# Expert rounds: one low part behind the last product, the token rows taken over one unit sooner

## The chip, the cores and the metric

One core of a Trainium2 chip runs the whole program. The metric is the device time of one execution in microseconds; of several runs the median counts.

## What is computed

The reference is one inference step of a two-layer backbone for 128 context tokens and 256 latent tokens of width 1024. Layer 0 mixes with a gated linear recurrence and short convolutions and ends in a dense SwiGLU; layer 1 mixes with attention and ends in a top-2-of-8 expert SwiGLU. The change lies in the experts, whose reference is:

```python
def swiglu(x, wg, wu, wd):
    return (jax.nn.silu(x @ wg) * (x @ wu)) @ wd

def moe(x, w_router_l, wg, wu, wd):
    logits = (x @ w_router_l).astype(jnp.float32)
    top_v, top_i = lax.top_k(logits, TOP_K)
    gates = jax.nn.softmax(top_v, axis=-1)
    ...
    for e in range(N_EXPERTS):
        out = out + combine[..., e:e + 1] * swiglu(x, wg[e], wu[e], wd[e])
    return out
```

All data are float32; an expert has a hidden width of 2816, so its three weights hold 34.6 MB.

## The kernel before

**Rounds.** The kernel gathers the tokens of an expert into tiles of 128 rows. A round is one expert on one tile. With these inputs there are nine rounds: eight in a loop over `i` that each engine runs for itself (`one_round(i, False)`), and one behind the loop (`one_round(last, True)`). In the text, round ends are those of the eight.

**Units.** A round has 36 units (`ROUND`), each a piece of weights of 128 x 2048 numbers (1024 KB). The hidden width is cut into six blocks, five of 512 and block 5 of 256, whose units have half the size. For each block there are two units of gate, two of up (from `GU_AT[j]`) and two of down (from `DN_AT[j]`). The last units of a round are 28 to 31 (gate and up of block 5), 32 and 33 (down of block 4), 34 and 35 (down of block 5).

**Splitting.** Each product of float32 numbers is made of three matmuls, of high and low parts. For each unit SP loads the raw weights (`unit_fill`, L627 to L637), ACT copies out the high part `e_hi` (`unit_high`, L1080), DVE subtracts it from the raw piece to get the low part `e_lo` (`unit_low`, L1467), and PE multiplies (L1985 for gate and up, L1998 for down). ACT and DVE work six units (`BLOCK`) ahead of PE: at step `u` they make the parts of unit `u + 6`, at the end of a round those of the next round. Raw weights are loaded twelve units ahead, into the place that PE has given free.

**Between the units.** When the up unit of a block is done (`AFTER_UP`), ACT applies silu to the gate's sum (L1123) and DVE multiplies it with up's (L1586). PE turns the product behind the unit named in `AFTER_TURN` (L1639; for block 5 that is unit 32), ACT copies its high part to `e_h` (L1128), DVE makes its low part (L1592), and the first down unit of the block waits for that. Behind unit `TURN_NEXT` (21) PE turns the gathered token rows of the next round. At step `TAKE_NEXT` (33) ACT copies their high part to `e_x` (L1108) and DVE makes the low part (L1573), in `turned_in`; PE's next round begins with a wait for that. At step 35 ACT copies the sums out (L1139) and POOL stores them.

**Order.** Each engine works through its instructions in the order in which they are written, and waits on semaphores that count up. DVE's order in a step of the loop is: product, low part of the turned block, take-over, then the low part of a unit. The semaphores of high and low parts count units, so their order has to stay that of the units.

Of the kernel before, what the change touches and what calls it, by code (L numbers as in the profile page):

```python
# [91 lines left out]
BLOCK, E_UNIT = 6, 2048  # L92
# [7 lines left out]
ROUND = len(E_UNITS)  # L100
AFTER_UP = {GU_AT[j] + 3: j for j in range(len(E_BLOCKS))}
AFTER_TURN = {5: 0, 9: 1, 15: 2, 21: 3, 27: 4, 32: 5}
TURN_NEXT, TAKE_NEXT = 21, 33
ROUNDS_MAX = EXPERTS * TILES
LIST_ROW, LIST_N, LIST_LAST = ROUNDS_MAX, 2 * ROUNDS_MAX, 2 * ROUNDS_MAX + 1

# [29 lines left out]
def hybrid_step(nc, consts, x_prompt, x_sample, state_lru, cache_k, cache_v, c, c_ctx, norm1_g, norm2_g,  # L136
# [5 lines left out]
    with ctx:  # L142
# [272 lines left out]
        def nth(i, j):  # L415
            return i * len(E_BLOCKS) + (HIDDEN_BASE + j + 1)
# [52 lines left out]
        def raw(c):  # L469
            return e_raw[c // BLOCK % 2][:, c % BLOCK, 0:unit_size(c)]  # L470

        def low_part(c):
            return e_lo[c // BLOCK % 2][:, c % BLOCK, 0:unit_size(c)]

        def high_part(c):
            return e_hi[:, c % BLOCK, 0:unit_size(c)]
# [10 lines left out]
        def up_bank(j):  # L487
            return 4 * (j % 2) + 1
# [669 lines left out]
        def _(dve):  # L1158
# [103 lines left out]
            for m in range(LC):  # L1262
                n = item_n["x", m]
# [42 lines left out]
            for m in range(LC):  # L1306
                n = item_n["v", m]
# [132 lines left out]
            for u, (t, h) in enumerate(units):  # L1440
                n = 384 if t else P
# [22 lines left out]
            def unit_low(c, of_round):  # L1464

                dve.wait_ge(hi_ok, of_round * ROUND + (SPLIT_BASE + c + 1))
                dve.tensor_tensor(low_part(c), raw(c), high_part(c).bitcast(F32), ALU.subtract).then_inc(lo_ok, 1)  # L1467
# [100 lines left out]
            def turned_in(count):  # L1568

                dve.wait_ge(xgt_a, count)  # L1570
                for hf in range(2):
                    c_ = slice(4 * hf, 4 * hf + 4)
                    ins = dve.tensor_tensor(e_x[:, 1, c_, :], ps[:, 6 + hf, :].rearrange("p (a b) -> p a b", a=4),  # L1573
                                            e_x[:, 0, c_, :].bitcast(F32), ALU.subtract)
                ins.then_inc(xgt_d, 1)
# [3 lines left out]
            def one_round(i, is_last):  # L1579

                for u in range(ROUND):
                    if u in AFTER_UP:
                        j = AFTER_UP[u]
                        w = E_BLOCKS[j]
                        dve.wait_ge(silu_ok, nth(i, j))
                        dve.tensor_tensor(hidden_buf[:, 0:w], hidden_buf[:, 0:w], ps[:, up_bank(j), 0:w],  # L1586
                                          ALU.mult).then_inc(h_ok, 1)
                    if u in AFTER_TURN:
                        j = AFTER_TURN[u]
                        w = E_BLOCKS[j]  # L1590
                        dve.wait_ge(ht_hi, nth(i, j))
                        dve.tensor_tensor(e_h[:, 1, 0:w // P, :], ps[:, up_bank(j), 0:w].rearrange("p (f t) -> p f t", t=P),  # L1592
                                          e_h[:, 0, 0:w // P, :].bitcast(F32), ALU.subtract).then_inc(ht_ok, 1)
                    if u == TAKE_NEXT and not is_last:
                        turned_in(i + 2)
                    if u + BLOCK < ROUND or not is_last:
                        unit_low((u + BLOCK) % ROUND, i + (u + BLOCK) // ROUND)

            with dve.Fori(0, last) as i:
                one_round(i, False)  # L1600
            one_round(last, True)

            dve.wait_ge(e_used, last * ROUND + (USED_BASE + ROUND))
# [466 lines left out]
```

## Time and profile before

| | us |
|---|---|
| median of the runs | 1785.23 |
| lowest and highest of the 3 runs | 1784.22, 1790.99 |
| span of the profiled execution | 1790.6 |
| PE busy | 1668.6 |
| DVE busy | 1105.1 |
| ACT busy | 906.0 |
| POOL busy | 157.6 |

The profile is of one execution. In the timelines a row gives the start, the time from there to the end of the group, the engine, the line and what is written from what; xN says how many instructions the row joins, and in brackets stands for how long the engine was idle before it and which work ended that. PE is TensorE's matmuls, SPq the load queue. In the expert rounds the granted TensorE clock is 1.00 of full speed.

### The profile page before, as it was taken

How to read it: one execution, taken by the hardware profiler on the slowest of the kernel's cores; microseconds unless marked ns; L12 is line 12 of the kernel's file. 1: busy time of each engine (PE TensorE's matmuls, PEld its weight loads, DVE VectorE, ACT ScalarE, POOL GpSimd, SP SyncE). 2: the span in 40 equal slices, each digit the busy share in tenths (PEclk: the TensorE clock that was granted, in tenths of full speed). 3: DMA queues.
4: the chain of work that ended last, by engine and by line, in shares of the span. 5: the costliest groups of instructions: out<-in, count | busy, mean ns of one | idle time of the engine just before them, and what ended most of it. 6: DMA issues, size and time to landing. Idle time of an engine off the chain costs nothing.

```text
span 1790.6 us, 21381 instructions
## 1 busy us (share of the span) xinstructions
PE 1668.6 (93%) x7972; PEld 1307.6 (73%) x7972; DVE 1105.1 (62%) x1035; ACT 906.0 (51%) x954; POOL 157.6 (9%) x101
## 2 busy tenths in 40 slices
PE   4999988999996899998689999999999999999996
PEld 2455546888886899774678888888888888888774
DVE  1324135333324622542677989889798979797996
ACT  3251124223324222312266868777777768686863
POOL 2000000100000200000030000000000000000383
PEclk8999999999998899999589999999999999999998
DMA  9978942853233533303378999999999999999991
GB/s 351 326 254 323 334 161 83 288 196 128 64 137 83 131 104 111 114 1 113 131 276 300 392 353 394 374 366 387 355 394 347 395 347 396 346 397 346 395 366 47
DMA packets 240527, 466.01 MB, mean 260 GB/s; under 512 B 29148, under 2 KB 72376, under 8 KB 240472
## 3 DMA queue, kind: packets, MB, share of 16 engines
q1 hardware_dynamic: 227808, 435.19, 67.7%
q0 software_dynamic: 6304, 22.12, 3.4%
q10 hardware_dynamic: 6360, 7.94, 1.3%
q8 instruction: 38, 0.62, 0.1%
q14 instruction: 17, 0.14, 0.0%
HBM read 447.35 MB, written 17.86 MB: 260 GB/s over the span
## 4 chain that ended last, share of the span: by engine, by line
PE 82%; DVE 8%; issue 5%; ACT 4%; DMA 1%; SPq 0%; DVEq 0%; ACTq 0%
PE ps L1985 26%; PE ps L1998 10%; PE ps L1764 10%; PE ps L1731 6%; PE ps L1781 5%; PE ps L1639 5%; DVE e_lo L1467 3%; PE ps L1820 3%; PE ps L1747 2%; PE ps L1921 2%; PE ps L1664 2%; ACT e_hi L1080 2%; PE ps L1858 2%; PE ps L1889 1%; PE ps L1840 1%
## 5 line engine op out<-in xcount | busy, mean ns | idle before, releaser
L1467 DVE TENSOR_TENSOR e_lo<-e_raw,e_hi 128x2048 fp32r<-128x2048 f32 (+1 forms) x324 | 695.2, 2170 | 107.3 <-ACT e_hi L1080 104.3
L1080 ACT ACTIVATE e_hi<-e_raw 128x2048 fp32r<-128x2048 f32 (+1 forms) x324 | 569.2, 1771 | 129.3 <-PE ps L1985 90.1
L1985 PE MATMUL ps<-e_hi,e_x 128*128 128x512 f32 (+1 forms) x1728 | 511.3, 376 | 7.1 <-DVE e_x L1573 7.1
L1985 PEld LDWEIGHTS ps<-e_hi,e_x 128*128 128x128 f32 x1728 | 316.4, 189 | 66.9 <-issue 10.8
L1985 PE MATMUL ps<-e_lo,e_x 128*128 128x512 f32 (+1 forms) x864 | 321.4, 372 | 0.0
L1998 PE MATMUL ps<-e_hi,e_h 128*128 128x512 f32 x792 | 223.5, 393 | 0.0
L1985 PEld LDWEIGHTS ps<-e_lo,e_x 128*128 128x128 f32 x864 | 163.3, 189 | 27.2
L1764 PE MATMUL ps<-split,hi_x 128*128 128x512 f32 (+1 forms) x576 | 172.1, 383 | 4.8 <-DVE lo_x L1344 4.8
L1998 PEld LDWEIGHTS ps<-e_hi,e_h 128*128 128x128 f32 x792 | 148.8, 190 | 30.2
L1998 PE MATMUL ps<-e_lo,e_h 128*128 128x512 f32 x396 | 122.9, 392 | 0.0
L1764 PEld LDWEIGHTS ps<-split,hi_x 128*128 128x128 f32 x576 | 103.9, 191 | 24.5 <-issue 5.2
L1731 PE MATMUL ps<-hn_t,ring 128*128 128x386 f32 x320 | 110.8, 499 | 1.4 <-DVE hn_t L1211 1.4
L1764 PE MATMUL ps<-split,lo_x 128*128 128x512 f32 (+1 forms) x288 | 108.9, 378 | 0.0
L1731 PEld LDWEIGHTS ps<-hn_t,ring 128*128 128x128 f32 x320 | 59.9, 192 | 55.5 <-issue 17.1
L1998 PEld LDWEIGHTS ps<-e_lo,e_h 128*128 128x128 f32 x396 | 74.9, 189 | 15.8
L1781 PE MATMUL ps<-extra_split,h_split 128*128 128x512 f32 x264 | 78.5, 397 | 0.7 <-DVE h_split L1370 0.7
L1333 DVE TENSOR_TENSOR split<-ring,split 128x1024 fp32r<-128x1024 f32 (+1 forms) x48 | 52.1, 1130 | 41.8 <-ACT split L957 41.8
L986 ACT ACTIVATE work<-ps 128x256 f32<-128x256 f32 (+1 forms) x36 | 13.2, 367 | 112.8 <-PE ps L1764 112.8
L1128 ACT ACTIVATE e_h<-ps 128x512 fp32r<-128x512 f32 (+1 forms) x54 | 30.5, 565 | 77.5 <-PE ps L1639 77.5
L1359 DVE TENSOR_TENSOR work<-work,ps 128x256 f32<-128x256 f32 (+1 forms) x36 | 14.3, 397 | 84.5 <-ACT work L986 84.5
L754 POOL DMA_DIRECT2D y_rows<-y_out x8 | 4.6, 578 | 676.8 <-ACT y_out L1139 676.8
L1764 PEld LDWEIGHTS ps<-split,lo_x 128*128 128x128 f32 x288 | 54.7, 190 | 10.6
(279 smaller groups left out, 1919.8 us busy)
## 6 DMA issues: line engine op xcount, KB each, us to landing
e_raw<-in_moe_w_gate_dram SPq DMA_DIRECT2D x90, 1024.0 KB, 11.0
e_raw<-in_moe_w_up_dram SPq DMA_DIRECT2D x90, 1024.0 KB, 11.4
e_raw<-in_moe_w_down_dram SPq DMA_DIRECT2D x90, 1024.0 KB, 11.0
ring<-in_w_mod_dram SPq DMA_DIRECT2D x36, 1024.0 KB, 7.0
mod_extra<-in_w_mod_dram SPq DMA_DIRECT2D x12, 1024.0 KB, 7.5
ring<-in_w_qkv_dram SPq DMA_DIRECT2D x6, 2048.0 KB, 8.9
ring<-in_w_in_dram SPq DMA_DIRECT2D x5, 2048.0 KB, 12.4
ring<-in_ffn_w_gate_dram SPq DMA_DIRECT2D x10, 1024.0 KB, 7.8
```

The lines of the kernel that those rows point to most:

```text
L1080: act.activation(high_part(c), raw(c), ACT.Copy).then_inc(hi_ok, 1)
L1333: dve.tensor_tensor(low, raw, high.bitcast(F32), ALU.subtract).then_inc(lo_ok, 1)
L1467: dve.tensor_tensor(low_part(c), raw(c), high_part(c).bitcast(F32), ALU.subtract).then_inc(lo_ok, 1)
L1639: return pe.transpose(dst, src, ident[0:src.shape[0], 0:src.shape[0]])
L1664: ins = pe.matmul(ps[32 * k:32 * k + 32, 6 + b % 2, :], cond[:, n % 2 * 4 + k, :], mod_unit(n)[:, k, :], start=(n % 2 == 0), stop=(n % 2 = ...
L1731: ins = pe.matmul(ps[:, n % PB, 0:W], slab(f)[:, k, m * P:(m + 1) * P], hn_t[:, k, :], start=(k == 0), stop=(k == KC - 1))
L1747: ins = pe.matmul(ps[:, OUT_BANKS[3 * f + t], :], y_t[:, k, TOK[t]:TOK[t] + P], slab(F_OUT + f)[:, k, :], start=(i == 0), stop=(i == KC - 1))
L1764: ins = pe.matmul(ps[:, 0, 0:2 * w], xt(c_), split[:, j % 2, part, c_, 0:2 * w], start=(c_ == 0 and n == 0), stop=(c_ == KC - 1 and n == 2))
L1781: ins = pe.matmul(ps[:, 2 + 2 * k + hf, :], h_split[:, part, f, :], wt[:, f, hf * 512:(hf + 1) * 512], start=(j == 0 and f == 0 and i == 0 ...
L1820: ins = pe.matmul(ps[:, n % 6, 0:W], qk_split(n, part)[:, k, :], tokens[:, k, :], start=(k == 0 and i == 0), stop=(k == KC - 1 and i == 2))
L1985: ins = pe.matmul(out, e_x[:, xt, ci, :], wt[:, kk, :], start=(ci == 0 and m == 0), stop=(ci == KC - 1 and m == 2))
L1998: ins = pe.matmul(ps[:, 2 + hf, :], e_h[:, part, f, :], wt[:, ff, hf * 512:(hf + 1) * 512], start=(j == 0 and f == 0 and m == 0), stop=(j ...
```

## The change

On DVE, the low part that belonged to step 30 (that of the next round's unit 0) is left out there and made in step 31 behind the product of block 5, ahead of that step's own (unit 1). `TAKE_NEXT` becomes 32, on ACT and on DVE: the copies and the subtractions of the next token rows come behind the turned block 5 in step 32, ahead of that step's own high and low part. In the last round nothing is made for a round behind it, so the first edit has no instruction to move; there `TAKE_NEXT` stands on ACT for a copy of 128 x 384 (L1132) and a 1 x 1 square root behind it, which move from step 33 to step 32. No instruction is added or removed.

```diff
-TURN_NEXT, TAKE_NEXT = 21, 33
+TURN_NEXT, TAKE_NEXT, LATE_LOW = 21, 32, 30
...
                     if u == TAKE_NEXT and not is_last:
                         turned_in(i + 2)
-                    if u + BLOCK < ROUND or not is_last:
-                        unit_low((u + BLOCK) % ROUND, i + (u + BLOCK) // ROUND)
+                    if u == LATE_LOW:
+                        continue
+                    for n in (u - 1, u) if u == LATE_LOW + 1 else (u,):
+                        if n + BLOCK < ROUND or not is_last:
+                            unit_low((n + BLOCK) % ROUND, i + (n + BLOCK) // ROUND)
```

## Rows read from the trace of the kernel before

**Rows 1.** The page: its first line and part 1, busy time, share, instructions.

```profile
span 1790.6 us, 21381 instructions
...
PE 1668.6 (93%) x7972; PEld 1307.6 (73%) x7972; DVE 1105.1 (62%) x1035; ACT 906.0 (51%) x954; POOL 157.6 (9%) x101
```

**Rows 2.** Waits of PE, 902 to 1790: total us, times, longest us.

```profile
PE ps L1639 <- DVE k_sb L1586: 14.6, 11, 3.3
PE ps L1985 <- DVE e_x L1573: 7.1, 9, 3.8
```

**Rows 3.** Timeline of PE: first round's end, then the second's last stop.

```profile
991.38 0.61 PE L1998 MATMUL ps<-e_hi,e_h 128*128 128x512 f32 x2
993.12 0.44 PE L1639 MATMUL ps<-k_sb 128*128 128x128 f32 x2 [1.12 <-DVE k_sb L1586]
993.31 0.71 PE L1998 MATMUL ps<-e_hi,e_h 128*128 128x512 f32 x2
...
995.69 1.07 PE L1998 MATMUL ps<-e_hi,e_h 128*128 128x512 f32 x4
...
998.41 0.61 PE L1998 MATMUL ps<-e_hi,e_h 128*128 128x512 f32 x2
999.44 0.49 PE L1985 MATMUL ps<-e_hi,e_x 128*128 128x512 f32 x1 [0.41 <-DVE e_x L1573]
...
1095.11 0.49 PE L1985 MATMUL ps<-e_hi,e_x 128*128 128x512 f32 x1 [0.41 <-DVE e_x L1573]
```

**Rows 4.** Timeline of DVE at the first round's end.

```profile
985.97 6.76 DVE L1467 TENSOR_TENSOR e_lo<-e_raw,e_hi 128x2048 fp32r<-128x2048 f32 x4 [0.75 <-ACT e_hi L1080]
992.65 0.41 DVE L1586 TENSOR_TENSOR k_sb<-k_sb,ps 128x256 f32<-128x256 f32 x1
992.98 2.28 DVE L1467 TENSOR_TENSOR e_lo<-e_raw,e_hi 128x2048 fp32r<-128x2048 f32 x1
995.18 0.41 DVE L1592 TENSOR_TENSOR e_h<-ps,e_h 128x256 fp32r<-128x256 f32 x1
995.82 2.29 DVE L1467 TENSOR_TENSOR e_lo<-e_raw,e_hi 128x2048 fp32r<-128x2048 f32 x1 [0.22 <-ACT e_hi L1080]
998.02 1.28 DVE L1573 TENSOR_TENSOR e_x<-ps,e_x 128x512 fp32r<-128x512 f32 x2
```

**Rows 5.** Timeline of ACT at the first round's end.

```profile
984.03 5.84 ACT L1080 ACTIVATE e_hi<-e_raw 128x2048 fp32r<-128x2048 f32 x4
989.77 0.37 ACT L1123 ACTIVATE k_sb<-ps 128x256 f32<-128x256 f32 x1
...
993.59 0.39 ACT L1128 ACTIVATE e_h<-ps 128x256 fp32r<-128x256 f32 x1 [1.65 <-PE ps L1639]
...
996.42 1.09 ACT L1108 ACTIVATE e_x<-ps 128x512 fp32r<-128x512 f32 x2 [0.64 <-PE ps L1998]
```

**Rows 6.** Timeline of PE: the turn of block 4, no wait before it.

```profile
982.67 0.39 PE L1998 MATMUL ps<-e_hi,e_h 128*128 128x512 f32 x1
982.90 0.60 PE L1639 MATMUL ps<-k_sb 128*128 128x128 f32 x4
```

**Rows 7.** Timelines, second round: the first product (DVE) and its turn (PE).

```profile
1013.86 0.68 DVE L1586 TENSOR_TENSOR k_sb<-k_sb,ps 128x512 f32<-128x512 f32 x1
...
1015.89 0.60 PE L1639 MATMUL ps<-k_sb 128*128 128x128 f32 x4
```

**Rows 8.** DMA queues, 905 to 1660 us: packets, MB, share of 16 engines.

```profile
q8 instruction: 4, 0.07, 0.0%
```

**Rows 9.** A stretch: us, busy us of PE, PEld, DVE, ACT, POOL; PEclk, DMA share, GB/s.

```profile
1020.00:1040.00 20.00, 20.00 (x92) 16.54 (x91) 18.40 (x10) 14.88 (x11) 0.00 (x0) 1.00 1.04 395
```

**Rows 10.** A load: its issue, its KB and us to landing, ACT's copy of it.

```profile
1008.06 2.03 SPq L637 DMA_DIRECT2D e_raw<-in_moe_w_down_dram  x1
...
e_raw<-in_moe_w_down_dram SPq DMA_DIRECT2D x1, 1024.0 KB, 14.7
...
1024.74 1.92 ACT L1080 ACTIVATE e_hi<-e_raw 128x2048 fp32r<-128x2048 f32 x1 [0.32 <-PE ps L1998]
```

## The prediction

> **What bounds the kernel now.** I read the page first: TensorE (PE) is busy for 93% of a span of 1790.6 us [rows 1], so only PE's idle time can be won. The PE waits from the first expert round to the end come next [rows 2]: PE stood still 11 times for the product of silu and up (DVE, L1586, 14.6 us) and 9 times for the token rows (DVE, L1573, 7.1 us). Then the timeline at the end of a round. There PE stops twice [rows 3]: 1.12 us before it turns the product of the last block (after unit 32) and 0.41 us before the first matmul of the next round. The same two stops, with 1.12 and 0.41 to 0.43 us, stand at the end of each of the first eight rounds; the next round starts 95.67 us later [rows 3]. The rest of [rows 2] is the 3.79 us at the very first round and three product waits in the last round, the longest 3.3 us. The edit leaves the last round's DVE order as it is (no unit follows there), so the eight ends count.
>
> Units at that end: 28 to 31 are gate and up of block 5, 32 and 33 down of block 4, 34 and 35 down of block 5. Units 36, 37, ... are units 0, 1, ... of the next round.
>
> **What each stop costs in matmul starts.** A matmul takes 0.39 us and the next starts 0.23 us after it, so the idle figures are short by 0.16. First stop: the two matmuls from 991.38 (0.61 long) put the last start of unit 32 at 991.60. Where nothing waits, a turn starts 0.23 us after the last matmul (982.67 to 982.90) [rows 6], so this one could start at 991.83 and starts at 993.12: 1.29 us lost. Second stop: the pair from 998.41 puts unit 35's last start at 998.64; the round could follow at 998.87 and starts at 999.44: 0.57 us lost. Each restart also stretches its first matmul (0.49 for 0.39) or pair (0.71 for 0.61) [rows 3], 0.10 us more.
>
> **The low part that moves.** DVE runs units 33, 34, 35 and 36 from 985.97 for 6.76 us, to 992.73; the last of a row of 2.28 us therefore starts at 990.45. The product (992.65, 0.41 us) comes behind it, though ACT had finished silu at 989.77 + 0.37 = 990.14 [rows 4, 5]. With unit 36 put behind it, the product runs at 990.45 to 990.86. PE wants it at 991.83, so the first stop goes, with 0.9 us in hand.
>
> **Where that stall goes.** DVE's sum up to the next step is unchanged. Product to next low part is 0.33 us (992.65 to 992.98) and a low part to the step behind it 2.20 us (992.98 to 995.18) [rows 4]: product 990.45, unit 36 at 990.78, unit 37 at 992.98, low part of the turned block (L1592) at 995.18. It starts there today. Unit 37's high part has long been there, since ACT goes on after silu and next waits, from 993.59 - 1.65 = 991.94 on, for the turn [rows 5]. DVE has no gap from 985.97 to 995.59, so this step can't come earlier, and unit 34 needs it. Unit 34 is the third of the four matmuls from 995.69, 996.14 today [rows 3]; without the first stop PE is there at 994.85. It then waits for 995.59. The restart after DVE's end is 0.06 us at the product (993.06 to 993.12) and 0.14 at the token rows (998.02 + 1.28 = 999.30 to 999.44). I take 0.14, the nearer kind, where a matmul waits for its own weights: 995.73. Of 1.29 us only 0.41 is left, less 0.10 for the stretched restart. The trace should show a new wait of L1998 for L1592, some 0.7 us, eight times.
>
> **The take-over behind unit 32.** ACT: the turn ends 1.29 us earlier, so its high part (L1128, 993.59 today) starts near 992.3 and the two copies of the token rows follow at once: 992.7 to 993.8, in place of 996.42 to 997.5 [rows 5]. Unit 38's high part (some 1.95 us; two whole and two half ones take 5.84 [rows 5]) now stands behind them and ends near 995.7; unit 39's follows there, today behind 997.5, so ACT is some 1.8 us ahead. DVE: right behind L1592 come the two subtractions, 995.5 to 996.8, and only then unit 38's low part, whose high part is ready (today DVE waits 0.22 us for it [rows 4]). PE's next round wants the rows at 995.73 + 0.10 + 12 x 0.227 = 998.55: 1.7 us in hand. The second stop goes: 0.57 and its stretch of 0.10. The wait for the turned rows has nothing queued that it could block: PE turned them behind unit 21. No DMA is issued by the moved steps; SP's loads and POOL's gather follow PE's and ACT's signals.
>
> Sum for one round: 0.41 - 0.10 + 0.57 + 0.10 = 0.98 us; times eight, 7.8 us.
>
> **What covers the moves in the next round.** ACT reaches it 1.8 us ahead of today, PE 0.98. The first product of a round runs at 1013.86 + 0.68 = 1014.54, PE turns it at 1015.89 [rows 7]: 1.35 us in hand. PE wants it 0.98 us sooner, so even a DVE that comes no sooner is in time by 0.37 us, and DVE's low parts hang on ACT's high parts, which do come sooner. I cost it at nothing; if DVE were later than today by a further 0.5 us, it would cost 0.1 us a round.
>
> **Bounds.** DVE's chain to 0.1 us, the restart from 0.06 to 0.14: 0.85 to 1.1 us a round, 6.8 to 8.8 us. In the last round POOL comes about 0.8 us earlier against PE, because ACT's output copies do (1.8 against 0.98), and beside POOL's work other low parts stretch; the three product waits there sum to 14.6 - 8 x 1.12 = 5.6 us. The sign is open; I put 1.5 us either way and take nothing. All in all a gain of 5.3 to 10.3 us.
>
> All this is a difference inside the profiled execution, whose span of 1790.6 us is near the slowest run shown (1790.99) and 5.4 us above the median. I take it from the median: 1785.23 - 7.8 = 1777.4 us, 0.44% less.
>
> **Rivals.**
> (a) *PE's own way back to the top of the loop.* The matmuls ahead of the loop's end and behind its start are now separated by a wait that may hide time which PE's instruction stream needs for the jump. If that floor lies at today's start, the second stop's 0.57 us stays: 0.3 to 0.4 us a round, about 3 us, 1782. For it: nothing in the trace shows a loop start without that wait. Against it: the eighth stop, where the loop is left, is as long as the others (0.41), and during the eight rounds the first instruction queue moved only 0.07 MB [rows 8]. The Trainium skill (Runtime: NRT & Kernel Launch, Instruction fetch mechanics) says that a taken branch to a page that isn't in the window forces a fetch before execution goes on; it would make (a) the outcome. The queue's 0.07 MB speaks against a refetch in each round. Chance 0.10.
> (b) *The loads bind.* DMA runs at a share of 1.04 and 395 GB/s from 1020 to 1040 us [rows 9]. The load issued at 1008.06 lands 14.7 us later, at 1022.8; ACT takes it at 1024.74 [rows 10]: 1.9 us in hand, 0.9 if PE comes 1 us earlier and the queue does not. Should that hand be empty, ACT stalls, and after another 1.35 us PE does; half the gain would go: 1781. The round's loads, 34.6 MB (33 units of 1024 KB's worth), take 88 us at 395 GB/s of 95.67, so the queue empties in each round. The Trainium skill (DMA: Bandwidth & Descriptors, Specifications) gives a limit of about 358 GB/s of HBM for a core; by it a round needs 97 us and nothing could be won, 1785. The 395 GB/s of the row say that it does not bind here. Chance 0.06.
> (c) *The new wait does not come*, because L1592 gets through sooner: both stops go whole, 1.29 + 0.57 + 0.2 = 2.1 us a round, 1769. Against it stands the unbroken chain of DVE. Chance 0.03.
> (d) *Slower: DVE stands at the product.* Units 36 and 37 and L1592 now queue behind the wait for silu. Today silu ends 0.31 us before DVE gets there. If ACT were late by x, L1592 and unit 34 would come x - 0.31 later; from x = 1.3 us the round is longer than today (0.98 gone), and at x = 2.4 us the kernel loses 9 us, 1794. ACT's run of high parts before silu has no gap (984.03, 5.84 us) [rows 5], so I give 0.03.
>
> **How the numbers follow.** The forecast has 0.78 (1774.9 to 1779.9, with the last round's bounds); (a) to (d) as given. Scatter of a median by some 1.5 us takes its lower end to 1773.5; upward the range takes in (a) and (b), to 1783. A measurement of this kernel can tell about 0.5%, 8.9 us. Faster by more than that: the lower quarter of the forecast and (c), 0.23. Slower: (d) and scatter, 0.04. The rest, 0.73, lies within.
>
> **What the profile after would show.** Right: no wait of L1639 for L1586 in the first eight rounds, no wait of L1985 for L1573 but the first, a wait of L1998 for L1592 of 0.6 to 0.8 us eight times, rounds of 94.7 us in place of 95.67. Wrong: L1998 without a wait (c); an idle PE at a round's first matmul put down to issue (a); ACT waiting for a DMA (b); DVE waiting for silu at L1586 with L1592 starting more than 9.5 us behind unit 33's low part, today 985.97 to 995.18 (d); a last round longer by over 1.5 us.

## The result

| | before | after |
|---|---|---|
| median of six runs each, us | 1785.78 | 1777.32 |
| lowest and highest, us | 1784.22, 1790.99 | 1770.70, 1779.91 |
| span of the profiled execution, us | 1790.6 | 1775.5 |

The ratio of the times is 0.9933, 95% interval 0.9913 to 0.9953: faster by 0.67%, just past the 0.5% that a measurement tells from no change. The median is the predicted one to 0.1 us. That is not the whole of it: the two profiles differ by 15.1 us, nearly twice the predicted 7.8. The page after, its first line and part 1:

```profile
span 1775.5 us, 21388 instructions
...
PE 1664.7 (94%) x7972; PEld 1306.8 (74%) x7972; DVE 1099.5 (62%) x1035; ACT 906.7 (51%) x954; POOL 160.0 (9%) x101
```

PE's waits after, from 899 us to the end (total us, times, longest us), the answer to [rows 2]. The line numbers behind the edit are 3 higher: L1639 is now L1642, L1985 is L1988, L1998 is L2001.

```profile
PE ps L2001 <- DVE e_h L1592: 6.2, 8, 0.8
PE ps L1988 <- DVE e_x L1573: 3.8, 1, 3.8
PE ps L1642 <- DVE k_sb L1586: 2.7, 1, 2.7
PE ps L2044 <- DVE y_out L1608: 1.0, 1, 1.0
```

The eight stops before the turn and the eight before the next round are gone, and in their place stands the predicted one, eight times, for the low part of the turned block. PE's timeline at the first round's end, to be laid beside [rows 3]:

```profile
990.46 0.62 PE L2001 MATMUL ps<-e_hi,e_h 128*128 128x512 f32 x2
990.92 0.38 PE L1642 MATMUL ps<-k_sb 128*128 128x128 f32 x2
991.06 0.71 PE L2001 MATMUL ps<-e_hi,e_h 128*128 128x512 f32 x2
...
993.44 0.61 PE L2001 MATMUL ps<-e_hi,e_h 128*128 128x512 f32 x2
994.83 0.70 PE L2001 MATMUL ps<-e_hi,e_h 128*128 128x512 f32 x2 [0.78 <-DVE e_h L1592]
...
997.22 0.62 PE L2001 MATMUL ps<-e_hi,e_h 128*128 128x512 f32 x2
997.68 0.39 PE L1988 MATMUL ps<-e_hi,e_x 128*128 128x512 f32 x1
```

The turn follows the last matmul of unit 32 at once (990.46 + 0.23 = 990.69 for that one's start, 990.92 for the turn). Unit 34 waits 0.78 us. The next round follows 0.23 us behind the last matmul (997.45 to 997.68), with an unstretched first matmul of 0.39 us. DVE at the same place, to be laid beside [rows 4]:

```profile
985.05 4.56 DVE L1467 TENSOR_TENSOR e_lo<-e_raw,e_hi 128x2048 fp32r<-128x2048 f32 x3 [0.75 <-ACT e_hi L1080]
989.53 0.42 DVE L1586 TENSOR_TENSOR k_sb<-k_sb,ps 128x256 f32<-128x256 f32 x1
989.86 4.49 DVE L1467 TENSOR_TENSOR e_lo<-e_raw,e_hi 128x2048 fp32r<-128x2048 f32 x2
994.27 0.42 DVE L1592 TENSOR_TENSOR e_h<-ps,e_h 128x256 fp32r<-128x256 f32 x1
994.60 1.28 DVE L1573 TENSOR_TENSOR e_x<-ps,e_x 128x512 fp32r<-128x512 f32 x2
```

From unit 33's low part to L1592 it is 994.27 - 985.05 = 9.22 us, and 9.21 us before: the sum of the chain did not move, as the prediction had it.

Where the 15.1 us lie is read from a table by stage. The stretches (us; busy us of PE, PEld, DVE, ACT, POOL; granted clock; DMA share; GB/s) are the eight rounds, the last round up to the final matmuls, and, of the kernel before, six microseconds inside the last round. First the kernel before, then after:

```profile
902.37:1669.28 766.91, 754.60 (x3601) 628.39 (x3601) 656.59 (x398) 568.41 (x427) 34.34 (x29) 1.00 0.99 366
1669.28:1772.66 103.38, 96.77 (x446) 79.82 (x446) 93.18 (x46) 64.69 (x51) 66.30 (x22) 0.97 0.77 287
1763.00:1769.00 6.00, 5.96 (x15) 4.80 (x16) 0.43 (x1) 0.50 (x2) 1.87 (x1) 0.51 0.00 0
```

```profile
901.06:1660.56 759.50, 753.27 (x3600) 629.49 (x3601) 655.34 (x397) 570.10 (x427) 33.00 (x29) 1.00 1.00 369
1660.56:1757.59 97.03, 93.42 (x446) 77.80 (x445) 89.31 (x47) 63.86 (x51) 65.34 (x20) 1.00 0.83 309
```

The eight rounds are 7.4 us shorter (predicted: 7.8), the last round 6.4 us (predicted: nothing, 1.5 either way), the work ahead of the first round 1.3 us, though no instruction of it changed. (The texts below that were written ahead of the runs put 7.7 us on the eight rounds and 6.3 on the last.) So two questions are open: does each round end follow the order of DVE as the prediction says, and why is the last round shorter, in which the edit moves nothing on DVE?

### The profile page after: what moved, and what is told of

It is laid out like the page before. It is cut to its first block, busy times and chain, and to the rows that moved or that the text cites. A ratio compares the mean times of both kernels' runs of the same rounds, so it can differ in the third digit from the quotient of the medians.

```text
span 1775.5 us, 21388 instructions
## 1 busy us (share of the span) xinstructions
PE 1664.7 (94%) x7972; PEld 1306.8 (74%) x7972; DVE 1099.5 (62%) x1035; ACT 906.7 (51%) x954; POOL 160.0 (9%) x101
## 4 chain that ended last, share of the span: by engine, by line
PE 85%; DVE 7%; issue 3%; ACT 3%; DMA 1%; SPq 0%; DVEq 0%; ACTq 0%
PE ps L1988 28%; PE ps L2001 12%; PE ps L1767 10%; PE ps L1734 6%; PE ps L1784 5%; PE ps L1642 4%; PE ps L1823 3%; DVE e_lo L1467 3%; PE ps L1750 2%; PE ps L1924 2%; PE ps L1667 2%; PE ps L1861 2%; PE ps L1892 1%; PE ps L1843 1%; ACT e_hi L1080 1%
## 5 line engine op out<-in xcount | busy, mean ns | idle before, releaser
L1988 PE MATMUL ps<-e_hi,e_x 128*128 128x512 f32 (+1 forms) x1728 | 510.3, 375 | 3.8 <-DVE e_x L1573 3.8
L1988 PEld LDWEIGHTS ps<-e_hi,e_x 128*128 128x128 f32 x1728 | 316.8, 189 | 60.5 <-issue 4.2
L1988 PE MATMUL ps<-e_lo,e_x 128*128 128x512 f32 (+1 forms) x864 | 321.8, 372 | 0.0
L2001 PE MATMUL ps<-e_hi,e_h 128*128 128x512 f32 x792 | 223.5, 391 | 6.2 <-DVE e_h L1592 6.2
L1988 PEld LDWEIGHTS ps<-e_lo,e_x 128*128 128x128 f32 x864 | 163.3, 189 | 27.2
L2001 PEld LDWEIGHTS ps<-e_hi,e_h 128*128 128x128 f32 x792 | 146.8, 188 | 38.8 <-DVE e_lo L1467 9.4
L2001 PE MATMUL ps<-e_lo,e_h 128*128 128x512 f32 x396 | 122.2, 390 | 0.0
L2001 PEld LDWEIGHTS ps<-e_lo,e_h 128*128 128x128 f32 x396 | 74.4, 188 | 15.7
L1767 PEld LDWEIGHTS ps<-split,lo_x 128*128 128x128 f32 x288 | 54.7, 190 | 10.5
```

What stands on the lines that cost most here:

```text
L1767: ins = pe.matmul(ps[:, 0, 0:2 * w], xt(c_), split[:, j % 2, part, c_, 0:2 * w], start=(c_ == 0 and n == 0), stop=(c_ == KC - 1 and n == 2))
L1988: ins = pe.matmul(out, e_x[:, xt, ci, :], wt[:, kk, :], start=(ci == 0 and m == 0), stop=(ci == KC - 1 and m == 2))
L2001: ins = pe.matmul(ps[:, 2 + hf, :], e_h[:, part, f, :], wt[:, ff, hf * 512:(hf + 1) * 512], start=(j == 0 and f == 0 and m == 0), stop=(j ...
```

## The experiments

The theory for the rounds: PE's stops follow DVE's order alone. For the last round I first took it for chance that the profile before showed 103.4 us. The rounds (the mean of the second to the eighth) and last rounds of all profiles, from the starts of the first matmuls of the rounds in PE's timelines, us (the last round up to the start of the final matmuls):

| kernel | first round starts | a round | last round |
|---|---|---|---|
| before | 902.37 | 95.69 | 103.38 |
| before, once more | 903.13 | 95.68 | 103.40 |
| low part alone | 900.57 | 95.37 | 98.45 |
| take-over alone | 894.90 | 94.98 | 103.25 |
| after | 901.06 | 94.70 | 97.03 |
| after, once more | 902.42 | 94.70 | 95.91 |
| one low part behind | 900.87 | 93.64 | 95.91 |
| before, short sums | 902.84 | 95.68 | 94.31 |
| after, short sums | 905.08 | 94.70 | 94.18 |
| before, late gathers | 900.07 | 95.68 | 98.47 |

**The kernel before once more.** No edit.

> The kernel before, unchanged, profiled a second time. The eight round ends took 7.7 us of the 15.1 us by which the two spans differ (1790.6 and 1775.5); 6.3 us lie in the last round (103.4 us before, 97.1 us after). Theory: rounds of 95.67 us again, 1.12 and 0.41 us of wait at each of the eight ends, and a last round that differs from 103.4 us, anywhere from 97 to 104, because how POOL's sums fall on DVE there changes from execution to execution. Rival: the last round is 103 us again, and the change itself shortened it.

PE's timeline in its last round: its first matmul, the third product wait and the final matmuls.

```profile
1669.98 0.49 PE L1985 MATMUL ps<-e_hi,e_x 128*128 128x512 f32 x1 [0.43 <-DVE e_x L1573]
...
1763.68 0.69 PE L1639 MATMUL ps<-k_sb 128*128 128x128 f32 x2 [3.27 <-DVE k_sb L1586]
1773.38 5.39 PE L2041 MATMUL ps<-y_out,xg 128*128 128x512 f32 x12 [0.96 <-DVE y_out L1605]
```

Time 1793.01 us. The last round is 103.40 us long, wait for wait that of the first profile (1.57, 0.79, 3.27). My theory that it changes from one execution to the next fell; the rival held. Something in the changed kernel shortens it.

**The low part alone.**

```diff
-TURN_NEXT, TAKE_NEXT, LATE_LOW = 21, 32, 30
+TURN_NEXT, TAKE_NEXT, LATE_LOW = 21, 33, 30
```

> Only the low part of unit 36 moves behind the product; the take-over stays behind unit 33. Theory: no wait of the turn for the product in the first eight rounds, a wait of 0.78 us of unit 34 for L1592, and the second stop stays: DVE makes unit 38's low part (2.2 us) ahead of the take-over, so the rows are ready some 0.5 us behind the last matmul's successor. Round 95.3 us, gain 8 x 0.35 = 2.8 us, ratio 0.9984. Rival, the whole first stop is won here: round 94.4, 10 us, ratio 0.9943.

PE's timeline, the first round's end:

```profile
993.98 0.70 PE L2001 MATMUL ps<-e_hi,e_h 128*128 128x512 f32 x2 [0.78 <-DVE e_h L1592]
997.36 0.49 PE L1988 MATMUL ps<-e_hi,e_x 128*128 128x512 f32 x1 [0.41 <-DVE e_x L1573]
```

Median 1779.81 us beside 1788.81, ratio 0.9950 (0.9934 to 0.9965). The ratio misses the theory's 0.9984 and looks like the rival's, the round does not: 95.37 us, as the theory has it, 0.32 us a round. The first stop turned into the wait for L1592, and the second stayed. Most of the rest of the gain is the last round, 98.45 us in place of 103.38, which the theory had not in its sum.

**The take-over alone.**

```diff
-TURN_NEXT, TAKE_NEXT = 21, 33
+TURN_NEXT, TAKE_NEXT = 21, 32
```

> Only the take-over moves behind unit 32; unit 36's low part stays ahead of the product. Theory: the first stop stays at 1.12 us, the second goes with its stretch: 0.57 + 0.10 = 0.67 us, round 95.0 us, gain 5.4 us, ratio 0.997. Rival, the two edits only work together: no gain, 1.000.

Median 1782.36 us beside 1788.81, ratio 0.9971 (0.9957 to 0.9985). PE's timeline shows one stop at a round's end, the first as it was:

```profile
986.62 0.44 PE L1639 MATMUL ps<-k_sb 128*128 128x128 f32 x2 [1.13 <-DVE k_sb L1586]
```

Round 94.98 us, 0.71 less than before (expected 0.67); the two edits add up (0.32 + 0.71 = 1.03, both together 0.99). Its last round is the long one, 103.25 us. So the short last round comes with the low part's move, not with the take-over's.

**One low part behind.** Of the two low parts of step 31 the second stands behind the turned block in step 32, ahead of the take-over.

```diff
-                    if u == LATE_LOW:
-                        continue
-                    for n in (u - 1, u) if u == LATE_LOW + 1 else (u,):
-                        if n + BLOCK < ROUND or not is_last:
-                            unit_low((n + BLOCK) % ROUND, i + (n + BLOCK) // ROUND)
+                    if LATE_LOW <= u < TAKE_NEXT:
+                        continue
+                    if u + BLOCK < ROUND or not is_last:
+                        unit_low((u + BLOCK) % ROUND, i + (u + BLOCK) // ROUND)
```

with, ahead of the take-over of step `u`,

```diff
+                    if LATE_LOW < u <= TAKE_NEXT and not is_last:
+                        unit_low((u - 1 + BLOCK) % ROUND, i + (u - 1 + BLOCK) // ROUND)
```

> As the changed kernel, but of the two low parts of step 31 the second (unit 37) goes into step 32, behind L1592 and ahead of the take-over. Theory: the only thing that holds unit 34 in the changed kernel is that L1592 stands behind 2.2 us of unit 37; L1592 then starts at 992.1 in place of 994.3 on the scale of the changed kernel, PE is at unit 34 at 993.9, and no PE wait is left at the round's end; the rows are ready 0.7 us ahead. Round 93.7 us, 16 us less than before, ratio 0.991 (last round aside). Rival: DVE's low parts now come too late for the first product of the next round (2.0 us in hand in the changed kernel), and 0.5 us or more a round stay as a wait of the turn.

All of PE's waits from 899 us on, and DVE's timeline at the first round's end:

```profile
PE ps L1989 <- DVE e_x L1573: 3.9, 1, 3.9
PE ps L1643 <- DVE k_sb L1586: 1.3, 2, 1.0
PE ps L2045 <- DVE y_out L1609: 1.0, 1, 1.0
...
988.91 0.41 DVE L1586 TENSOR_TENSOR k_sb<-k_sb,ps 128x256 f32<-128x256 f32 x1
989.25 2.29 DVE L1467 TENSOR_TENSOR e_lo<-e_raw,e_hi 128x2048 fp32r<-128x2048 f32 x1
991.45 0.42 DVE L1592 TENSOR_TENSOR e_h<-ps,e_h 128x256 fp32r<-128x256 f32 x1
```

Median 1766.58 us beside 1788.81, ratio 0.9872 (0.9852 to 0.9893), the fastest kernel here. L1592 stands 2.54 us behind the product in place of 4.74, and no round end has a wait left: 93.64 us a round, 2.05 less than before. The rival's wait at the next round's first turn did not come. This is what shows that in the changed kernel only unit 37's place holds unit 34.

**Short sums.** In the last round POOL weighs and adds the rows of the rounds before it, tile by tile. Here these sums work on 8 of 1024 columns, so x lacks most of the experts' rows of those rounds; done to the kernel before and to the changed one.

```diff
-                a, b = got[:, 0, :], got[:, 1, :]
+                a, b = got[:, 0, 0:8], got[:, 1, 0:8]
...
-                ordered(pool.tensor_tensor(a, a, gate_b[:, min(t, 1), :], ALU.mult))
-                pool.tensor_tensor(x[:, t, :], x[:, t, :], a, ALU.add).then_inc(summed, 1)
+                ordered(pool.tensor_tensor(a, a, gate_b[:, min(t, 1), 0:8], ALU.mult))
+                pool.tensor_tensor(x[:, t, 0:8], x[:, t, 0:8], a, ALU.add).then_inc(summed, 1)
```

> The kernel before, but POOL's four kinds of sums in the last round work on 8 of 1024 columns (so most of the experts' rows of the rounds ahead of the last are left out of x). Theory: the last round's three product waits (1.57, 0.79 and 3.29 us) and the slow matmuls behind the last of them come from POOL's sums lying on DVE's low parts; without the sums they go and the last round takes 93 to 95 us in place of 103.4; the rounds stay at 95.67. Ratio 0.995. Rival, the last round is slow for another reason: 103 us again.

> The changed kernel with POOL's sums cut to 8 columns in the same way. Theory: last round as long as in the kernel before with the same cut, to 0.5 us, rounds of 94.70; the two differ by 7.7 us from the first expert round to the end, that is by the eight round ends alone. Rival, the edit itself shortens the last round: it stays 5 us or more shorter than in the other.

The waits of PE from the last round's start on, of the kernel before with short sums:

```profile
PE ps L2041 <- DVE y_out L1605: 1.0, 1, 1.0
PE ps L1985 <- DVE e_x L1573: 0.4, 1, 0.4
```

Medians 1780.87 and 1775.38 us beside 1790.19, ratios 0.9941 (0.9921 to 0.9960) and 0.9914 (0.9889 to 0.9940). The last rounds are 94.31 and 94.18 us: no product wait is left in either, and nearly all that is left between the two kernels lies in the eight rounds. From the first round on they differ by 6.5 us and not by 7.7, as the first round of the second is 97.72 us long beside 97.21. So POOL's sums cost the last round 9.1 us before, and after 2.9 us by the first profile and 1.7 by the second.

**Late gathers.** In the kernel before, POOL waits ahead of the last round's gathers for PE's unit 4.

```diff
             pool.wait_ge(gb_ok, 32 * 4)
+            pool.wait_ge(e_used, last * ROUND + (USED_BASE + 5))
+            pool.sem_inc(pool_go, 1)
             for t in range(TILES):
```

> The kernel before with one wait more, on POOL, ahead of the gathers of the last round: for PE's unit 4 of that round. In the kernel before the two gathers of the first tile were issued 11.1 to 14.3 us behind the last round's start, in the changed kernel 10.0 to 19.4, so POOL's sums start at 20.8 and at 27.0 us. Theory: where POOL's sums fall in the last round sets its length, and nothing in the changed kernel's order does; with the gathers held to 13.7 us and more, the sums start near 25 to 28 us and the last round takes 97 to 99 us, 4 to 6 us less than before, with rounds of 95.67 as before. Ratio 0.997. Rival, the shift of the sums is not the cause: 103 us or more.

Median 1786.25 us beside 1790.19, ratio 0.9973 (0.9955 to 0.9991); rounds of 95.68 us and a last round of 98.47, with one product wait of 2.68 us in it. The sums start 26.9 us behind the last round's start, in place of 20.8. With DVE's order of before, the shift of POOL's sums alone brings 4.9 us: their place, not DVE's order, makes the long last round.

**The changed kernel once more.** No edit.

> The changed kernel, unchanged, timed once more beside the kernel before, and profiled a second time. Up to here: six timed runs each give 8.5 us less (1785.78 to 1777.32), the profiles from the first expert round to the end 14.0 us less (7.7 in the round ends, 6.3 in the last round), and the start of the first round lies anywhere from 894.9 to 905.1 us in nine profiles, in work that no kernel here touches. Theory: the last round is 97 us again, and with more runs the ratio goes to 14 / 1789 below 1, 0.992. Rival: the last round's 6.3 us are the profiles' own, the timed runs gain the round ends alone: 0.9956.

Median 1775.11 us (six runs) beside 1785.57 (eleven), ratio 0.9926 (0.9903 to 0.9948); rounds of 94.70 and a last round of 95.91 us, even shorter than in the first profile. The interval holds the theory's 0.992 and leaves the rival's 0.9956 out.

## What happens in the last round

The timelines of POOL and DVE around the first gathers, the kernel before first. DMA_INDIRECT is the issue of a gather; the DVE row that follows covers its start.

```profile
1680.38 0.97 POOL L763 DMA_INDIRECT got<-y_rows,pos_i  x1 [7.13 <-issue]
1681.66 1.87 POOL L763 DMA_INDIRECT got<-y_rows,pos_i  x1 [0.31 <-issue]
1690.11 6.84 POOL L769 TENSOR_SCALAR got<-got,route 128x1024 f32<-128x1024 f32 x2 [6.59 <-DMA got<-y_rows,pos_i]
...
1680.38 2.32 DVE L1467 TENSOR_TENSOR e_lo<-e_raw,e_hi 128x2048 fp32r<-128x2048 f32 x1
```

```profile
1670.57 4.46 POOL L763 DMA_INDIRECT got<-y_rows,pos_i  x1 [6.91 <-issue]
1675.33 4.67 POOL L763 DMA_INDIRECT got<-y_rows,pos_i  x1 [0.30 <-issue]
1687.57 6.01 POOL L769 TENSOR_SCALAR got<-got,route 128x1024 f32<-128x1024 f32 x2 [7.57 <-DMA got<-y_rows,pos_i]
...
1669.70 2.28 DVE L1467 TENSOR_TENSOR e_lo<-e_raw,e_hi 128x2048 fp32r<-128x2048 f32 x1
1674.10 0.68 DVE L1586 TENSOR_TENSOR k_sb<-k_sb,ps 128x512 f32<-128x512 f32 x1
```

Before, POOL begins the first gather just as a low part starts on DVE, and is through in 0.97 us. After, POOL begins 0.87 us into a low part and is held for 4.46 us, over the rest of that one and the whole of the next, until DVE's product, which reads PSUM, has come (1674.10); it is through 0.93 us behind the product's start, and the second gather takes 4.67 us. In the nine profiles whose gathers wait for nothing else, those of kernels with the unmoved low part got the first one through in 0.97 to 1.09 us (four profiles), and those with the moved one took 4.01 to 4.75 us (five), each through 0.92 or 0.93 us behind the start of the product. So the edit did reach the last round: POOL begins there 10.0 us behind the round's start in place of 11.1, and meets DVE's row of low parts at another place. The sums start 27.0 us behind the last round's start in place of 20.8. That the held gathers move the sums is read from these rows, and that the sums' place sets the last round's length was shown by the late gathers; that DVE's low parts are what holds a gather is the reading of the profiles and was not tried by itself. The gathers of token rows inside the loop bear it out. From the second round on they take 2.21 to 2.23 us in nine profiles, begun some 0.93 us into a low part that the product follows. With one low part behind, they fall 0.33 us into a low part that a second one and then L1592 follow, and take 5.0 us. Either way they are through 0.94 to 0.97 us behind the start of the instruction that reads PSUM. The kernel before, then one low part behind:

```profile
1108.27 2.21 POOL L730 DMA_INDIRECT xg<-hn_rows,idx_now  x1 [0.80 <-POOL idx_now L727]
```

```profile
1105.16 5.02 POOL L730 DMA_INDIRECT xg<-hn_rows,idx_now  x1 [0.81 <-POOL idx_now L727]
```

But the place at which a gather begins does not decide alone. With late gathers the first one begins 0.83 us into a low part that has another right behind it, nearly as after, and is through in 2.31 us:

```profile
1683.13 2.31 POOL L765 DMA_INDIRECT got<-y_rows,pos_i  x1 [10.76 <-PE ps L1987]
...
1682.30 4.48 DVE L1469 TENSOR_TENSOR e_lo<-e_raw,e_hi 128x2048 fp32r<-128x2048 f32 x2
```

Why the border between two low parts let this one through and not those of the changed kernel and of one low part behind stays open. The Trainium skill (SBUF — State Buffer, SBUF: two separate sides) says that a VectorE instruction with two inputs in SBUF and a GpSimd instruction that reads SBUF share a pair of ports, that whichever starts first holds it for its whole instruction and that the other is blocked. The rows agree in part: the low part has two such inputs and the product, with which the held gathers got through, has one in PSUM. But the changed kernel's gather was held beyond the end of the first low part (1669.70 + 2.28 = 1671.98), through a whole further one.

What the place does is seen at the end of the last round. DVE, POOL (the last tile's sums begin with L769) and PE before, then DVE and POOL after (three low parts of units 33 to 35):

```profile
1753.73 8.93 DVE L1467 TENSOR_TENSOR e_lo<-e_raw,e_hi 128x2048 fp32r<-128x2048 f32 x3 [0.47 <-ACT e_hi L1080]
...
1748.87 6.50 POOL L769 TENSOR_SCALAR got<-got,route 128x1024 f32<-128x1024 f32 x2 [3.67 <-DMA got<-y_rows,pos_i]
...
1763.04 0.69 PE L1639 MATMUL ps<-k_sb 128*128 128x128 f32 x2 [3.29 <-DVE k_sb L1586]
1763.38 1.20 PE L1998 MATMUL ps<-e_hi,e_h 128*128 128x512 f32 x2
...
1769.25 0.62 PE L1998 MATMUL ps<-e_lo,e_h 128*128 128x512 f32 x2
```

```profile
1744.92 4.56 DVE L1467 TENSOR_TENSOR e_lo<-e_raw,e_hi 128x2048 fp32r<-128x2048 f32 x3 [0.25 <-ACT e_hi L1080]
...
1747.16 7.90 POOL L769 TENSOR_SCALAR got<-got,route 128x1024 f32<-128x1024 f32 x2 [4.48 <-DMA got<-y_rows,pos_i]
```

Before, the last tile's sums lie on these low parts, which take 8.93 us in place of 4.56; the product comes late, PE stands still for 3.29 us, and then its granted clock is 0.51 from 1763 to 1769 (the table by stage), the lower of its two levels, 1.2 GHz. Fourteen matmuls take 5.87 us (1763.38 to 1769.25) in place of 14 x 0.227 = 3.18. The 1.00 told for the expert rounds ahead of the prediction holds for the eight; in the last round the mean is 0.97. After, the last tile's sums begin only at 1747.16, 2.24 us into these low parts, which keep their length (4.56 us, as at the first round's end); it is the first two instructions of the sums that take longer (7.90 us for 6.50). In the last round one product wait of 2.66 us is left, at full clock. The sum: 1.57 + 0.78 + 3.29 - 2.66 = 3.0 us of waits and 2.7 us of slow clock, 5.7 of the 6.4.

A wait of that size does not always leave the clock alone. With the low part alone the last round has one of 2.35 us, with late gathers one of 2.68. Stretches right behind these two, then around that of the changed kernel:

```profile
1712.60:1716.00 3.40, 3.40 (x10) 2.72 (x9) 3.40 (x2) 2.40 (x2) 2.42 (x1) 0.51 1.06 389
```

```profile
1715.20:1718.60 3.40, 2.74 (x9) 2.35 (x10) 3.40 (x4) 1.59 (x2) 3.10 (x2) 0.50 1.05 388
```

```profile
1707.50:1712.00 4.50, 4.11 (x20) 3.50 (x21) 4.50 (x3) 2.99 (x3) 3.05 (x2) 1.00 1.05 389
```

In the first two the clock is at the lower level for 3.4 us, in the third it is not. Eight matmuls behind the wait take 3.50 us with the low part alone (1712.55 to 1716.05) and 1.93 us in the changed kernel (1708.30 to 1710.23). That is 1.6 us, less 0.3 for the shorter wait: 1.3 of the 1.4 us by which that last round (98.45) exceeds 97.03.

## Why the prediction was right and wrong

**The first stop goes, and comes back in front of unit 34.** Right to some hundredths: wait 0.78 us (predicted some 0.7), restart 0.14 us behind DVE (994.69 to 994.83), stretched pair 0.70 for 0.61. The low part alone shows it, and with unit 37 moved too the wait is gone. One reading was off without harm to the sum: the pair behind the turn (993.31, 0.71 us) was put down to the restart, but it is 0.71 us after too (991.06), where nothing waits. That stretch goes with the turn.

**The take-over removes the second stop.** Right: 0.71 us a round alone, predicted 0.67, no wait for anything behind.

**The sum of a round,** 0.98 us predicted: 95.69 to 94.70. Over the eight rounds 7.4 us and not 7.8, as the first one gives 0.45 (97.07 to 96.62); that one's length differs from profile to profile, 96.6 to 97.7 in the three with the changed order. In the second profile of the changed kernel it is 97.70, and the eight rounds gain 6.3 us. Why it differs stays open.

**The cover in the next round.** Right: no turn waits for a product in the first eight rounds.

**The last round was taken at nothing, 1.5 us either way.** Here the step failed: it is -6.4 us in one profile and -7.5 in the other. I had the link (POOL comes earlier against PE) and left its sign open, but priced it as a shift of 0.8 us. POOL did come 1.1 us earlier (10.0 us behind the round's start in place of 11.1). What came of it is a switch: the gathers are held or they are not, and the sums start 6 us later. And the 5.6 us of waits that I named as its size leave out the slow clock behind the longest of them, 2.7 us.

**The median.** 1777.32 against 1777.4 is luck: the sum left out the last round's gain, and from the first round on both profiles of the changed kernel are 13.8 us shorter than the first of the kernel before. The interval of the ratio allows that (8.4 to 15.5 us). The start of the first round, in work that no kernel here touches, lies between 894.9 and 905.1 us in ten profiles; that six runs of each kernel don't average this out is likely, not shown. With eleven and six runs the difference is 10.5 us, ratio 0.9926 (9.3 to 17.3 us by its interval). So the case to which I gave 0.23, faster by more than 0.5%, is the one that came, and 0.73 stood on the other side of a bound 1.1 us from my time.

**The rivals.** (a) is out: the round follows the last matmul by 0.23 us at the top of the loop (997.68), so the way back costs PE nothing. (b) is out: ACT waits for no load after, though the share of DMA over the eight rounds rises from 0.99 to 1.00. (c) did not come by itself, and was had by moving unit 37 as well. (d) did not come: the product starts with DVE's low part done, not with silu.

## What to carry to other kernels

When a step is moved ahead on an engine that runs without a gap, add up that engine's order to the next step that someone waits for: the stall goes there, and what sits between the two is the next thing to move (unit 37's low part, another 1.06 us a round). A phase in which another engine's work falls on this one is part of the change even if no instruction of it moves: compare where it falls before and after, and ask whether a small shift can switch something. And when pricing a stall of two or three microseconds on TensorE, allow for slow matmuls behind it.

## What the hardware showed that I had not expected

The issue of a gather by POOL took 0.97 us or 4.46 us beside DVE's row of low parts, and in five profiles a held one was through 0.92 to 0.93 us behind the start of a DVE instruction with one input in PSUM. A stall of PE of 3.29 us was followed by 6 us at half clock (0.51), and stalls of 2.35 us (low part alone) and 2.68 us (late gathers) by 3.4 us of it (0.51 and 0.50). Stalls of 1.12 us at each round's end and of 2.66 us in the changed kernel were not: at this size the length of the stall alone does not tell.
